# Order of the first loads, and the place of the first span's u projection and pooling

### Which function is being tuned?

```
h   = rmsnorm(x) * g_pre_mix
[u | q | k | v] = h @ w_in                       # 512 columns each
y_pool = (trailing means of u over 2, 4, 8, 16 positions, minus u) @ w_pool_mix, scaled, @ w_br_pool
y_sb   = stick_breaking_attention(q, k, v) @ w_br_sb        # 8 heads of 64
m   = (sigmoid(gate_a) * y_pool + sigmoid(gate_b) * y_sb) @ w_out,   gates = h @ w_gate + b_gate
x   = x + rmsnorm(m) * g_post_mix
x   = x + rmsnorm(relu(rmsnorm(x) * g_pre_mlp @ w_up)^2 @ w_down) * g_post_mlp
```

### Which lines change?

Three things. First, the casts of the four w_in chunks wait for x tiles 1, 3, 5, 7 (before: the first for none, the others for 3, 5, 7), and x tiles 4 to 7 are queued once the first weights have landed. Second, U of span 0 stands right behind V of span 0, and U of span 1 behind V of span 1 (before: both behind V of span 1). Third, the pooling of span 0 runs beside the twelve units that begin with T1 of span 1, one part each (before: two parts per unit from U of span 1 on), that of span 1 begins one gate column earlier, and both keep their u in X1; U of span 1 is evacuated only after the pooling of span 0.

```diff
-    for _kind in ("T1", "Q", "K", "V"):
+    for _kind in ("T1", "Q", "K", "V", "U"):
         _add(_kind, _p, 4)
-for _p in range(2):
-    _add("U", _p, 4)
...
         if _p == 0:
-            _at = AT_U[("U", 0, 0, 0)] + 4 + _k // 2
+            _at = AT_U[("T1", 1, 0, 0)] + _k
         elif _p == 1:
-            _at = AT_U[("GA" if _k % 2 == 0 else "GB", 0, 2 + _k // 2, 0)]
+            _at = AT_U[("GA" if _k % 2 == 0 else "GB", 0, 1 + _k // 2, 0)]
...
         def upool(p, i):
-            if p == 1:
+            if p < 2:
                 return X1[:, i * 528:(i + 1) * 528]
-            if p == 0:
-                return ATf[:, 6144 + i * 528:6672 + i * 528] if i < 3 else H2f[:, (i - 3) * 528:(i - 2) * 528]
...
                 elif kind == "U":
                     if a == 0:
-                        e.wait_ge(hb1, 8 if p < 2 else 4 * p + 4)
+                        e.wait_ge(hb1, 4 * p + 4)
+                        if p == 1:
+                            e.wait_ge(plt, 4)
...
                     if p == 0 and g == 0:
-                        e.wait_ge(hb1, 8)
                         e.wait_ge(s_icn, 16)
...
-            for m in range(4):
-                if m:
-                    e.wait_ge(s_x[2 * m + 1], 16)
+            for m, i in enumerate((1, 3, 5, 7)):
+                e.wait_ge(s_x[i], 16)
                 cast(m)
...
                 load_x(i)
                 if i == 0:
                     e.dma_start(out=GN[:, 0:1024], in_=gains_d[0]).then_inc(s_gain[0], 16)
-                    e.dma_start(out=PSC[:], in_=pscale_d).then_inc(s_psc, 16)
-                    e.dma_start(out=BGT[:], in_=bgate_d).then_inc(s_bgt, 16)
+            e.dma_start(out=PSC[:], in_=pscale_d).then_inc(s_psc, 16)
+            e.dma_start(out=BGT[:], in_=bgate_d).then_inc(s_bgt, 16)
+            e.wait_ge(s_w[0], 16)
             for i in range(4, 8):
                 load_x(i)
```

### Where does the old version spend its time?

How to read it: one execution, slowest core, us unless ns; L and a number is a source line. 1 busy time by engine, 2 the same in 40 slices (tenths; PEclk the granted TensorE clock), 3 DMA queues, 4 the chain that set the end, 5 groups by cost and what they waited for, 6 DMA issues and landing times.

```text
span 1200.9 us, 20316 instructions; the slowest of 8 cores (1187.2 to 1200.9 us)
## 1 busy us (share of the span) xinstructions
PE 1040.4 (87%) x6352; PEld 480.3 (40%) x6352; DVE 680.8 (57%) x897; ACT 585.9 (49%) x1064; POOL 403.1 (34%) x431
## 2 busy tenths in 40 slices
PE   1898686899899888789999998896999998969996
PEld 1444233344344433344444443443444443434442
DVE  2336687657965466478696546664666563243301
ACT  3556444465465445456656544446655643263211
POOL 0133343232334455323333445550233553200003
PEclk9999898899999989899999998997999989979999
DMA  9823494868564827933756373462232303924441
GB/s 238 215 54 80 102 197 79 281 121 183 120 131 102 190 69 238 233 128 110 206 135 183 64 183 115 150 230 104 86 127 70 142 29 120 301 112 125 156 141 70
DMA packets 29864, 171.65 MB, mean 143 GB/s; under 512 B 4288, under 2 KB 4288, under 8 KB 16192
## 3 DMA queue, kind: packets, MB, share of 16 engines
q1 hardware_dynamic: 23184, 129.32, 31.4%
q0 software_dynamic: 6576, 41.03, 20.3%
HBM read 173.62 MB, written 37.75 MB: 176 GB/s over the span
## 4 chain that ended last, share of the span: by engine, by line
PE 62%; DVE 14%; DMA 9%; issue 8%; ACT 5%; POOL 1%; DVEq 1%; SPq 1%; POOLq 0%; ACTq 0%
PE pd L485 16%; PE pd L490 15%; PE pd L467 7%; PE pd L456 6%; PE pt L421 4%; DVE RR L725 4%; DMA WS<-w_down 3%; PE pd L475 3%; PE po L435 3%; PE pz L410 3%; DMA WS<-w_gb 2%; PE pd L480 2%; DMA WS<-wbf 2%; PE pd L459 2%; DMA ATB<-x 1%
## 5 line engine op out<-in xcount | busy, mean ns | idle before, releaser
L725 DVE TENSOR_TENSOR_SCAN RR<-pz,RR,MSK 128x512 f32<-128x512 f32 x192 | 235.6, 1269 | 114.0 <-ACT pz L542 112.9
L829 POOL TENSOR_TENSOR AA<-RR 128x1024 bf16<-128x1024 f32 (+3 forms) x160 | 265.4, 1659 | 7.8 <-DVE RR L725 2.4
L485 PE MATMUL pd<-H,WS 128*128 128x512 bf16 x1024 | 237.8, 389 | 9.8 <-ACT H L571 5.2
L490 PE MATMUL pd<-WS,ATB 128*128 128x512 bf16 x1024 | 239.2, 388 | 5.8 <-DMA WS<-w_down 5.8
L542 ACT ACTIVATE pz<-pz 128x512 f32<-128x512 f32 (+3 forms) x320 | 151.4, 514 | 137.1 <-PE pz L410 137.1
L485 PEld LDWEIGHTS pd<-H,WS 128*128 128x128 bf16 x1024 | 98.1, 100 | 131.8 <-issue 24.4
L549 ACT ACTIVATE AS<-pt 128x1024 bf16<-128x1024 bf16 (+3 forms) x160 | 143.9, 899 | 5.4 <-PE pt L421 5.3
L490 PEld LDWEIGHTS pd<-WS,ATB 128*128 128x128 bf16 x1024 | 96.9, 99 | 123.7 <-issue 16.2
L784 DVE TENSOR_TENSOR ATB<-pd,HB 128x512 bf16<-128x512 f32 x128 | 87.2, 687 | 103.4 <-ACT HB L605 98.5
L605 ACT ACTIVATE HB<-pd 128x512 f32<-128x512 f32 x128 | 76.5, 597 | 142.0 <-PE pd L485 126.5
L467 PE MATMUL pd<-HT,WS 128*128 128x512 bf16 x512 | 127.3, 403 | 16.9 <-DMA WS<-w_gb 11.5
(11 more groups left out here) (102 smaller groups left out, 949.7 us busy)
## 6 DMA issues: line engine op xcount, KB each, us to landing
WS<-wbf SPq DMA_DIRECT2D x54, 1024.0 KB, 6.0
wbf<-WS SPq DMA_DIRECT2D x22, 1024.0 KB, 10.1
WS<-wbf SPq DMA_DIRECT2D x20, 768.0 KB, 5.9
WS<-w_up POOLq DMA_DIRECT2D x12, 1024.0 KB, 11.2
WS<-w_down POOLq DMA_DIRECT2D x12, 1024.0 KB, 10.7
WS<-w_gb POOLq DMA_DIRECT2D x12, 768.0 KB, 8.9
X<-x SPq DMA_DIRECT2D x16, 512.0 KB, 9.8
out<-X SPq DMA_DIRECT2D x16, 512.0 KB, 8.4
```

Source lines behind the costliest of these rows:

```text
L485: i = e.matmul(bank(u), wblk(u, 8 * (a % 4) + k), H2[:, k, :], start=k == 0, stop=k == 7)
L490: i = e.matmul(bank(u), AT[:, 8 * (j % 4) + f, a * 128:(a + 1) * 128], wblk(u, 4 * f, 512), start=j % 4 == 0 and f == 0, stop=j % 4 == 3 a ...
L725: e.tensor_tensor_scan(out=r[:, hd, c0 + 1:513], data0=PZ[(2 * n + hd) % 3][:, c0:512], data1=MSK[:, 0:512 - c0], initial=1.0 if t["diag"] ...
L829: e.tensor_tensor(out=AA[n % 3][:, :, c0:512], in0=r[:, :, c0:512], in1=r[:, :, c0 + 1:513], op=ALU.subtract).then_inc(su_d, 1)
```

### How long did it take before?

| what | value |
|---|---|
| median of 3 runs | 1200.73 us |
| profiled execution's own time | 1202.44 us |
| its span (slowest core) | 1200.9 us (cores 1187.2 to 1200.9) |
| TensorE (PE) busy | 1040.4 us, 87% |
| VectorE (DVE) busy | 680.8 us, 57% |
| ScalarE (ACT) busy | 585.9 us, 49% |
| GpSimd (POOL) busy | 403.1 us, 34% |
| scan on DVE, 128x512, mean | 1269 ns |
| chain that ended last | PE 62%, DVE 14%, DMA 9%, issue 8%, ACT 5% |

### What did the forecast say?

The prediction took TensorE (87% busy) as the bound, with only its gaps in the first 145 us to give back. Front 5 us plus middle 8 us made 13 us, 1200.7 to 1188 us, range 1178 to 1198.

### What happened to the run time?

Faster: a run takes 0.54% less time than it did.

The changed kernel takes 1196.17 us (median of 7 runs) against 1202.35 us before, in the same series; the ratio is 0.9946, with a 95% interval of [0.9931, 0.9962]. That is some 6 us faster (6.2 by the medians, 6.5 by the ratio), half of what was forecast. The profiled execution took 1194.5 us, with a span of 1193.0 us on its slowest core.

A forecast was written before the change was run, and what follows sets the result against it.

The forecast's parts named there:

- The four tiles and the gains some 6 us sooner: Kernel start: with the first cast held until two x tiles land, four x tiles and the gains come some 6 us sooner.
- The later weights gain nothing: Front: weights after the first land no sooner, as the same bytes still have to pass; last weight estimated at 50 us.
- I expect about 2 us of the 6 to be lost in waiting: Front: the moved u matmuls need the last weight, so about 2 us of the 6 go in waiting for it.
- the way to the other side: Front: held x tiles, squares between evacuations, full banks, later last weight and delayed scans use up the gains; 1203 us, slower 0.02.
- Middle: 8 us: First span's pooling blocks scans, losing some 14 us; moved to units with VectorE half idle, less 6 us new waits, gains 8.
- 1 us for the u projection in the hole before the second span's projections: TensorE's 3.20 us hole before the second span's projections: the moved u units fill it, counted as 1 us, within the front's 5.
- The two waits of 3.17 and 5.75 us: Middle, before the change: TensorE stands 3.17 and 5.75 us for scans that the first span's pooling blocks.
- 6 us of new waits: Middle: two scans and two pooling steps per slot outlast the slot's matmuls, so 6 us of new waits are expected.
- Everything behind it is bound as before: After front and middle: the rest of the kernel stays bound as before and keeps the 13 us gain.

### Why the prediction had the direction right and the size wrong

The main cause of the measured outcome: three effects of 5 to 7 us each, of which one had the wrong sign in the forecast and one was not in it. Moving the first span's u and pooling gained 7 us. Beginning the second span's pooling one gate column earlier gained another 5 us, and had no term in the forecast. The new order of the first loads lost 5 us, where 4 had been forecast as a gain (6 sooner, less 2 of waiting). Together that makes the some 6 us that were measured (1202.35 to 1196.17 us, ratio 0.9946). These sizes are read from stretches of the traces. The times of the same pairs of kernels scatter about them, 4.7 and 7.7 us for the move, 3.2 and 7.1 us for the column, 4.5 and 5.3 us for the load order, with some 2 to 4 us of uncertainty each (an estimate from the intervals). Without the unpriced column the change gained 3.2 us (1200.56 us, ratio 0.9973), a quarter of the forecast: half of the gain is luck.

**"The four tiles and the gains some 6 us sooner": right, and worth nothing.** The fourth x tile landed at 13.8 us instead of 20.9 us, the gains at 8.7 us instead of 15.7 us, and the first projection started at 23.1 us instead of 29.5 us (means of the cores), 6.4 us sooner. But TensorE only reached the next missing transfer sooner.

**"The later weights gain nothing", "I expect about 2 us of the 6 to be lost in waiting": this is the step that failed.** The prediction took it that the same bytes pass in either order, so that the last weights land where they did. They didn't: V's weights had landed at 48.4 us instead of 42.4 and U's at 57.4 instead of 51.7 (means). With x tiles 4 to 7 held until the first weights had landed, V's cast, which waits for tile 5, was issued at 33.9 us instead of 24.3 (on the slowest core of either kernel). K's weights had landed at 30.3 us by then, so the cast queue had run dry: 8.4 us passed without a cast under way, and the same bytes then moved later. TensorE stood 6.24 us for V's weights on the slowest core, and the sixteen matmuls after that took 5.51 us instead of 3.62 as the granted clock had dropped to its lower level. With the load order put back and all else kept, the kernel took 1191.15 us, 5.0 less; the new load order alone made the kernel before slower, 1208.63 us, a ratio of 1.0037. Releasing only x tiles 4 to 7, with the casts still behind x, took 1189.43 us, with V's cast issued at 21.3 us (mean): the hold of x is the cause, and holding back the first cast costs nothing that these runs show. Moving V's cast ahead while x stayed held did not mend it (1193.0 us): V's weights were then there at 36.5 us, but the first held tile landed at 35.0 us instead of 30.8, ScalarE squared it ahead of Q's evacuations, and V started at 47.9 us, hardly before the 48.5 us of the changed kernel. The prediction did name this chain, ScalarE's squares and a later last weight, but as the way to the other side and not as the likely one, though the row it rested on showed the cast of U issued right after a wait for the landing of x.

On such a stretch the Trainium skill ("DMA: Bandwidth & Descriptors", section "Queues, rings and completion order") says that each DMA engine takes the queues that have work for it in turn, packet by packet. Where both queues had packets under way, the traces agree: 67 cast packets and 66 others between 40 and 44 us in the changed kernel (core 2), 176 and 184 between 15 and 25 us with x not held (core 7). The cast queue's 4.5% of the engines' time between 30 and 40 us is no case of it, as V's cast started its first packet only at 38.7 us, when x and the mask had landed (37.5 us). On all eight cores 3.7 to 5.5 us passed from the issue of V's cast to its first packet; what this time goes to stays open.

**"Middle: 8 us", and 1 us for the u projection in the hole before the second span's projections: right in kind, 7 us of 9.** The runs move u and pooling together. With both moved, the stretch from V of the first span to its branches got 7 us shorter, measured twice: 98.8 to 91.5 us with the new load order, and 96.4 to 89.5 us with the old. In the first pair TensorE's waits for scans fell from 11.4 to 7.5 us (means of the cores), its busy time from 79.2 to 76.5 us as the granted clock rose from 0.89 to 0.92, and the hole from 3.3 to 2.7 us, so u filled 0.6 us of it. The two waits of 3.17 and 5.75 us went, and one of 4.76 us came, where 6 us of new waits had been allowed for. In that wait the scan stands behind a row of pooling steps from 96.53 to 100.6 us on the slowest core, and 1.26 us of it are a meeting with GpSimd: the addition over 527 columns took 1.97 us instead of 0.71. Of 128 such additions in the changed kernel (all cores) 56 began while GpSimd's subtraction was running, and these took 1.95 to 2.40 us; the other 72 took 0.71 us, also the 16 during which GpSimd began its subtraction.

The Trainium skill ("SBUF — State Buffer", section "SBUF: two separate sides") describes such a pair: a VectorE operation with two SBUF inputs and a GpSimd operation take a shared port in turn, each for a whole instruction. The trace agrees: in all 56 cases the addition ended 0.56 to 0.57 us after the subtraction that had begun before it, so it got most of its own 0.71 us only then.

**"Everything behind it is bound as before": wrong.** The change also began span 1's pooling at gate column 1 instead of 2, and the prediction put no price on that. At the end of the first span's gates TensorE waits for VectorE's normalised x of the third span, 6.58 us at the longest on one core before and 2.74 us after, since four pooling steps no longer stand between two of the normalisations. With only this column put back the kernel took 1200.56 us; with only this column, the kernel before took 1196.5 us (ratio 0.9941 [0.9919, 0.9963]). In both kernels and all six variants the stretch from branches to output tells the same: 66.9 to 67.0 us with the late column, 60.8 to 63.2 us with the early one.

### What carries over to other kernels?

Price every line of a diff, also a shifted index: look at what stands behind it on the same in-order engine, and which other engine waits for that. When loads are put into another order on a DMA that is full, write down for each consumer the time at which its transfer is issued and lands; that the total of the bytes stays the same says nothing of the second and third consumer. And a wait that was put in to give one transfer free way (here x behind the first weights) delays all that is chained to it, such as the cast that waits for x.

### What did the runs show of the hardware?

Where both DMA queues had packets under way, they moved the same number of packets and not the same share of time: with all of x queued early, 176 cast packets and 184 of x between 15 and 25 us, with 77.9% and 21.8% of the engines' time. The cast packets were the longer ones, 0.71 us against 0.19 us (worked out from these shares of 16 engines). So x tile 7 needed 30 us from issue to landing (7.4 to 37.4 us), and K's weights, issued at 13.8 us, landed before it, at 31.9 us: landings don't follow the order of issue across the queues.

A cast that met an empty cast queue started its first packet 1.4 to 2.8 us after its issue while two x tiles were left on the other queue (the first cast of the changed kernel, eight cores), and 3.7 to 5.5 us after it beside more of x, the mask and the stores (V's cast). The cause of that delay stays open.

The same VectorE addition (128x527, f32) took 0.71 us, or up to 2.40 us when GpSimd's subtraction had begun before it. When the addition began first, it kept its 0.71 us. Two meetings of the slow kind, on core 2 of the changed kernel; first VectorE's two additions, then GpSimd's two subtractions, which begin 0.06 us earlier:

```profile
77.23 1.97 DVE L692 TENSOR_TENSOR X<-X 128x527 f32<-128x527 f32 x1
...
97.00 1.97 DVE L692 TENSOR_TENSOR X<-X 128x527 f32<-128x527 f32 x1
```

```profile
77.17 1.47 POOL L826 TENSOR_TENSOR AA<-RR 128x768 bf16<-128x768 f32 x1
...
96.94 1.46 POOL L826 TENSOR_TENSOR AA<-RR 128x768 bf16<-128x768 f32 x1
```
